# A hybrid RWKV-7 and attention layer on 8 cores: key blocks stored singly, T fetched ahead of raw weights, two slabs cut inside a residual, GpSimd given a quarter of each cut in the tail

**Profile.** How to read it: one execution, slowest core, us unless ns; L and a number is a source line. 1 busy time by engine, 2 the same in 40 slices (tenths; PEclk the granted TensorE clock), 3 DMA queues, 4 the chain that set the end, 5 groups by cost and what they waited for, 6 DMA issues and landing times.

```text
span 1222.3 us, 19610 instructions; the slowest of 8 cores (1201.0 to 1222.3 us)
## 1 busy us (share of the span) xinstructions
PE 1054.9 (86%) x8242; PEld 792.0 (65%) x8242; DVE 798.0 (65%) x1073; ACT 618.7 (51%) x711; POOL 63.6 (5%) x137
## 2 busy tenths in 40 slices
PE   5989889999799997999979889888777777667778
PEld 3867666778667785677867567666545555445566
DVE  5678543667435674346744278899777777777777
ACT  5544133542334522344322376787666666666665
POOL 0101001101020110110100100000000000000000
PEclk9799989999899998999989979999989999999978
DMA  8443632233422244222451599899999999999992
GB/s 238 136 121 105 151 115 78 70 99 106 129 71 85 78 135 113 87 59 88 124 141 36 212 335 345 300 334 347 333 342 343 337 341 342 340 337 343 334 341 103
DMA packets 71969, 246.81 MB, mean 202 GB/s; under 512 B 31653, under 2 KB 33061, under 8 KB 50117
## 3 DMA queue, kind: packets, MB, share of 16 engines
q1 hardware_dynamic: 59082, 244.77, 61.4%
q10 hardware_dynamic: 12800, 0.79, 0.7%
HBM read 240.75 MB, written 4.78 MB: 201 GB/s over the span
## 4 chain that ended last, share of the span: by engine, by line
PE 37%; DMA 33%; DVE 17%; ACT 7%; issue 3%; POOL 1%; ACTq 1%; SPq 0%; DVEq 0%; POOLq 0%
DMA raw_ring<-w_up 8%; PE bank L402 7%; DMA raw_ring<-w_down 7%; PE bank L399 7%; PE bank L449 6%; DMA raw_ring<-w_gate 6%; PE bank L403 5%; DMA raw<-w_mix 4%; DVE w_lo L1434 3%; PE bank L1450 3%; PE bank L1451 3%; DMA VT_t<-solved_scratch 2%; DVE w_lo L394 2%; DMA raw_ring<-ple_gate 2%; ACT w_hi L1430 2%
## 5 line engine op out<-in xcount | busy, mean ns | idle before, releaser
L399 PE MATMUL bank<-in_hl,w_hi 128*128 128x512 f32 x544 | 243.8, 448 | 47.1 <-DMA VT_t<-solved_scratch 27.2
L402 PE MATMUL bank<-in_hl,w_hi 128*128 128x512 f32 x544 | 232.7, 428 | 0.0
L403 PE MATMUL bank<-in_hl,w_lo 128*128 128x512 f32 x544 | 219.6, 404 | 0.0
L1434 DVE TENSOR_TENSOR w_lo<-raw_ring,w_hi 128x2048 fp32r<-128x2048 f32 x73 | 167.1, 2290 | 37.5 <-ACT w_hi L1430 37.0
L399 PEld LDWEIGHTS bank<-in_hl,w_hi 128*128 128x128 f32 x544 | 105.7, 194 | 97.4 <-DMA VT_t<-solved_scratch 28.9
L1430 ACT ACTIVATE w_hi<-raw_ring 128x2048 fp32r<-128x2048 f32 x73 | 139.5, 1912 | 52.5 <-DMA raw_ring<-w_down 19.0
L1450 PE MATMUL bank<-w_hi,hn_hl 128*128 128x512 f32 x208 | 90.8, 436 | 43.6 <-DVE w_lo L1434 43.4
L402 PEld LDWEIGHTS bank<-in_hl,w_hi 128*128 128x128 f32 x544 | 105.5, 194 | 31.0 <-issue 6.8
L403 PEld LDWEIGHTS bank<-in_hl,w_lo 128*128 128x128 f32 x544 | 105.4, 194 | 20.1
L394 DVE TENSOR_TENSOR w_lo<-raw,w_hi 128x1024 fp32r<-128x1024 f32 x70 | 92.3, 1326 | 34.4 <-ACT w_hi L388 34.0
L388 ACT ACTIVATE w_hi<-raw 128x1024 fp32r<-128x1024 f32 x70 | 73.5, 1052 | 67.9 <-DMA raw<-w_mix 67.0
(11 more groups left out here) (278 smaller groups left out, 1916.2 us busy)
## 6 DMA issues: line engine op xcount, KB each, us to landing
raw<-w_mix SPq DMA_DIRECT2D x104, 512.0 KB, 4.4
raw_ring<-w_down SPq DMA_DIRECT2D x40, 1024.0 KB, 23.6
raw_ring<-w_gate SPq DMA_DIRECT2D x39, 1024.0 KB, 23.4
raw_ring<-w_up SPq DMA_DIRECT2D x38, 1024.0 KB, 23.4
raw_ring<-w_out SPq DMA_DIRECT2D x15, 1024.0 KB, 10.2
raw_ring<-ple_gate SPq DMA_DIRECT2D x14, 1024.0 KB, 23.1
raw<-w_up SPq DMA_DIRECT2D x6, 1024.0 KB, 23.8
raw<-w_gate SPq DMA_DIRECT2D x5, 1024.0 KB, 23.1
```

What stands on the lines that cost most here:

```text
L399: nc.tensor.matmul(out, w_h, x_hi, start=start, stop=False, skip_group_check=True)
L402: nc.tensor.matmul(out, w_h, x_lo, start=False, stop=False, skip_group_check=True)
L403: return nc.tensor.matmul(out, w_l, x_hi, start=False, stop=stop, skip_group_check=True)
L1434: nc.vector.tensor_tensor(lo_slot(n), raw_slot(n), hi_slot(n).bitcast(F32), ALU.subtract).then_inc(lo_ready, 1)
```

**Starting point.**

| | us |
|---|---|
| median of 3 runs | 1229.49 (1229.17 to 1231.46) |
| the profiled execution | 1224.1 |
| its span on core 0, the slowest | 1222.3 |
| the other cores | 1201.0 to 1221.8 |
| TensorE, VectorE, ScalarE, GpSimd busy | 1054.9, 798.0, 618.7, 63.6 |

**Computes.**

```python
u = rmsnorm(h, attn_norm_g) @ w_in
y_rwkv = rwkv7_mix(u_rwkv, ...)      # token shift, LoRAs, a scan over tokens
y_fox  = fox_mix(u_fox, ...)         # causal attention with a forget-gate bias
h = h + concatenate([y_rwkv, y_fox]) @ w_out
hn = rmsnorm(h, ffn_norm_g)
h = h + (silu(hn @ w_gate) * (hn @ w_up)) @ w_down
e = rmsnorm(p @ ple_proj, ple_norm_g)
gate = sigmoid(rmsnorm(h, ple_gate_norm_g) @ ple_gate_w + ple_gate_b)
h = h + gate * e
```

**Modification.** There are five parts. Key blocks are stored singly: each of the eight 16x16-block places is sent from `M_t` by a transfer of its own, four on SP and four on ScalarE (`store_key_block`, at slot 4), straight into the layout that the solve wants, and one transfer takes the whole (128 KB). The solve's place moves from slot 14 to 12. T is fetched ahead of the raw slab and V behind it; slab 8 is rounded and subtracted at later slots. In the head, the sum of squares is multiplied in the middle of LoRA slab 3, and slab 3's subtraction stands between the additions. In a residual two slabs are cut inside it. And from tail slab 3 on, VectorE subtracts 1536 columns and GpSimd the last 512 (`subtract_last_block`); TensorE's last product of a slab and the next load of its slot wait for GpSimd as well.

```diff
 LARGE = [s for s, kind in enumerate(GROUP_ORDER) if kind[0] not in "RQ"]
 
 
-round_at = lambda s: (2, 9) if s in (2, 5) else (0, 8)
-subtract_at = lambda s: (10, 13) if s in (2, 5) else (3, 10)
+round_at = lambda s: (2, 9) if s in (2, 5) else (12, 14) if s == 8 else (0, 8)
+subtract_at = lambda s: (10, 13) if s in (2, 5) else (13, 15) if s == 8 else (3, 10)
...
-SOLVE_SLOT, SOLVE_RATE = 14, 3
-TAKE_SLOT, RETURN_SLOT = 9, 32
+SOLVE_SLOT, SOLVE_RATE = 12, 3
+STORE_SLOT, RETURN_SLOT = 4, 32
 X_SLOTS, D_SLOTS = (43, 51), (48, 54)
 CHAIN_SLOTS = [*range(57, 64), 72, *range(80, 96)]
...
 
 
     def block_in_keys(hb):
-        row = 2 * NC * CH
-        return bass.AP(keys_dram, SB * hb * row + SB * hb % CH, [[CH, 2 * NC], [row, SB], [1, SB]])
+        return bass.AP(keys_dram, SB * hb * SB * SB, [[SB, SB], [SB * SB, 2 * NC], [1, SB]])
+
+    def store_key_block(eng, hb):
+        eng.dma_start(block_in_keys(hb), all_keys[of_block(hb), :, SB * hb % CH:SB * hb % CH + SB]
+                      ).then_inc(S("keys_stored"), 16)
 
     def block_in_solved(hb):
...
-        if st == TAKE_SLOT:
-            act.wait_ge(S("keys_stored"), 32 * (g + 1))
+        if st == STORE_SLOT:
+            act.wait_ge(S("M_ready"), GRAM_PIECES * g + 3)
             for hb in range(1, P // SB, 2):
-                act.dma_start(block_t[of_block(hb)], block_in_keys(hb)).then_inc(S("blocks_landed"), 16)
+                store_key_block(act, hb)
         if st == RETURN_SLOT:
             act.wait_ge(S("blocks_solved"), 2 * g + 2)
-                dve.wait_ge(S("blocks_landed"), 128 * (g + 1))
+                dve.wait_ge(S("blocks_landed"), 16 * (g + 1))
             else:
                 dve.wait_ge(S("solve_step"), 28 * g + 2 * j - 2)
...
+            after(sp, S("last_block_ready"), pool_cuts(n - RING))
         sp.dma_start(raw_slot(n), slab_source(n)).then_inc(slab_landed[n % RING], 16)
...
 
+    FIRST_SHARED = 3
+    pool_cuts = lambda n: n - FIRST_SHARED + 1
+    own_part = lambda n: slice(0, SLAB if n < FIRST_SHARED else SLAB - WIDE)
+
     def subtract_tail_slab(dve, n):
+        part = own_part(n)
         dve.wait_ge(hi_ready, cut_count(n))
-        nc.vector.tensor_tensor(lo_slot(n), raw_slot(n), hi_slot(n).bitcast(F32), ALU.subtract
+        nc.vector.tensor_tensor(lo_slot(n)[:, part], raw_slot(n)[:, part], hi_slot(n)[:, part].bitcast(F32), ALU.subtract
                                 ).then_inc(lo_ready, 1)
+
+    def subtract_last_block(pool, n):
+        part = slice(SLAB - WIDE, SLAB)
+        pool.wait_ge(hi_ready, cut_count(n))
+        nc.gpsimd.tensor_tensor(lo_slot(n)[:, part], raw_slot(n)[:, part], hi_slot(n)[:, part].bitcast(F32), ALU.subtract
+                                ).then_inc(S("last_block_ready"), 1)
 
 
...
         nc.tensor.matmul(bank[:], both_parts(x), hi_slot(n)[:, cols], start=start, stop=False, skip_group_check=True)
+        if block == N_WIDE - 1:
+            after(nc.tensor, S("last_block_ready"), pool_cuts(n))
         return nc.tensor.matmul(bank[:], both_parts(x), lo_slot(n)[:, cols], start=False, stop=stop,
                                 skip_group_check=True)
...
             nc.scalar.activation(sums_stage[:, c, :], psum[c][:], ACT.Copy).then_inc(S("sums_staged_act"), 1)
+        round_tail_slab(act, slab + 2)
         for k in range(QUARTERS):
             act.wait_ge(S("hn_scaled"), QUARTERS * w + k + 1)
             nc.scalar.activation(hn_hl[:, quarter(k), 0, :], scaled_t[:, quarter(k), :], ACT.Copy
                                  ).then_inc(S("hn_hi_ready"), 1)
             if k == 1:
-                round_tail_slab(act, slab + 2)
+                round_tail_slab(act, slab + 3)
         nc.scalar.activation(square_t[:], h_t[:], ACT.Square).then_inc(S("h_squared"), 1)
 
...
         low(0)
+        subtract_tail_slab(dve, slab + 2)
+        low(1)
         scaled(2)
-        low(1)
-        subtract_tail_slab(dve, slab + 2)
+        subtract_tail_slab(dve, slab + 3)
+        low(2)
         scaled(3)
-        low(2)
         low(3)
 
 
...
             def store_keys(g):
-                for half in range(2):
-                    sp.wait_ge(S("M_ready"), GRAM_PIECES * g + 2 * half + 1)
-                    sp.dma_start(keys_dram.ap()[:, NC * half:NC * (half + 1), :], all_keys[:, NC * half:NC * (half + 1), :]
-                                 ).then_inc(S("keys_stored"), 16)
+                sp.wait_ge(S("M_ready"), GRAM_PIECES * g + 3)
+                for hb in range(0, P // SB, 2):
+                    store_key_block(sp, hb)
 
 
             def take_blocks(g):
-                sp.wait_ge(S("keys_stored"), 32 * (g + 1))
-                for hb in range(0, P // SB, 2):
-                    sp.dma_start(block_t[of_block(hb)], block_in_keys(hb)).then_inc(S("blocks_landed"), 16)
+                sp.wait_ge(S("keys_stored"), 128 * (g + 1))
+                sp.dma_start(block_t[:].rearrange("p r c -> p (r c)"), keys_dram.ap()).then_inc(S("blocks_landed"), 16)
 
 
...
-            def fetch_solved(g):
+            def fetch_T(g):
                 sp.wait_ge(S("solved_stored"), 128 * (g + 1))
+                sp.dma_start(T_t, solved_dram.ap()[:, 2 * NC:]).then_inc(S("T_landed"), 16)
+
+            def fetch_V(g):
                 back = solved_dram.ap()
-                sp.dma_start(T_t, back[:, 2 * NC:]).then_inc(S("T_landed"), 16)
                 sp.dma_start(V_t[:, NC:], back[:, NC:2 * NC]).then_inc(S("V_landed"), 16)
                 for upper in range(2):
...
                         store_solved(g)
+                        fetch_T(g)
                     if slab_of(g, s) + 3 < IN_SLABS:
                         load_slab(sp, slab_of(g, s) + 3, between=(lambda: take_blocks(g)) if s == 6 else None)
                     elif s == 6:
                         take_blocks(g)
                     if s == 7:
-                        fetch_solved(g)
+                        fetch_V(g)
                     if s == 6:
                         sp.dma_start(g2_t[:], d["g2"][g]).then_inc(S("g2_landed"), 16)
...
             for n in range(LORA_SLABS):
-                if n == LORA_SLABS - 1:
-                    pe_norm_x(pe)
-                multiply_slab(pe, n, bank=lora_bank[n], width=lora_width(n),
+                def norm_at_half(kt):
+                    if n == LORA_SLABS - 1 and kt == HALF:
+                        pe_norm_x(pe)
+                multiply_slab(pe, n, side=norm_at_half, bank=lora_bank[n], width=lora_width(n),
                               input_ready=(lambda kt: pe.wait_ge(S("in_ready"), kt + 1)) if n == 0 else None)
 
...
             round_slab(act, 3)
+            round_slab(act, 4)
             act.wait_ge(S("norm_summed"), NORM_X)
             rsqrt(act, rstd_x[:], aux[:], scale=1.0 / D_MODEL, bias=cb(CB_RMS)).then_inc(S("norm_ready"), 1)
             table(act, SIGMOID)
-            round_slab(act, 4)
             act_arrival_lora(act, 0)
             round_slab(act, 5)
...
             add_squares(3, 0, 12, 2)
+            subtract_slab(dve, 3, halves=(0,))
             add_squares(4, 2, 14, 2)
+            subtract_slab(dve, 3, halves=(1,))
             add_squares(5, 0, 2, 2)
             add_squares(6, 0, 1, 1)
-            subtract_slab(dve, 3)
             nc.vector.tensor_scalar(q_gain[:], gain_of("q_g"), HD ** -0.5, None, ALU.mult).then_inc(S("q_gain_ready"), 1)
             dve.wait_ge(S("ones_landed"), 32)
             dve.wait_ge(S("consts_landed"), 32)
             dve.wait_ge(S("q_gain_ready"), 1)
+            subtract_slab(dve, 4)
             dve.wait_ge(S("norm_ready"), NORM_X)
-            subtract_slab(dve, 4)
             dve_arrival_lora(dve, 0)
             dve_arrival_lora(dve, 1)
...
                 pool_attention(pool, s, kt, last)
+            for n in range(FIRST_SHARED, N_SLABS):
+                subtract_last_block(pool, n)
 
 
 
```

**Estimate beforehand.** TensorE's holes for T bound mixing, DMA the tail's middle. Mixing −17.1, head −1.4, quarter +4, residual −3 and end +0.5 gave −17.0 us: 1229.5 to 1212.5, given as 1213 (own range 1206 to 1220; wider range 1199 to 1224).

**Outcome.** Faster: a run takes 1.4% less time than it did.

The changed kernel took 1213.07 us (median of four runs, 1210.93 to 1214.23), the kernel before beside it 1229.96: a ratio of 0.9859, interval 0.9842 to 0.9877. The forecast was 1213. That the two agree so closely is partly luck, as the stages show. The table is worked out from the two profiled executions (1224.1 and 1213.6 us), as a mean over the eight cores: the time of ScalarE's first rounding of a tail slab, of VectorE's first copy to `sums_stage` in each residual, and of the last instruction; the last columns are their differences.

A forecast was written before the change was run, and what follows sets the result against it.

The forecast's parts named there:

- Key blocks: Mixing: storing key blocks singly starts the four groups' solves earlier by 5.7, 0.8, 2.0 and 1.4 us.
- A solve starts 7.0 us after the rounding: ... earlier by 5.7: Mixing: 4.5 us for stores plus 2.5 for the take; group 0's solve starts at 131.3 instead of 137.02.
- The evacuation behind 12 steps: Mixing: slab 6's bank evacuated some 2.8 us later against the solve's start; a 0.9 us wait, free before a longer T wait.
- T ahead of raw weights: Mixing: T lands in 4.4 instead of 6.2 us, 1.8 us a group (0 to 2.5), with V just making its step.
- That pays where TensorE waits for u_t: Head: slab 4 starts up to 2.9 us earlier, paying at TensorE's 1.38 us wait at 74.52; −1.4 us (0 to −3).
- the +4 at the start: Tail, 16 slabs up to the first residual: GpSimd's quarter adds 0.51 us a slab, taken as +4 us (0 to +8).
- −3: Tail, first residual: cutting two slabs inside it regains 3 us of the 4.6 of transfer lost (−4.6 to +2.8).
- ten cuts at +0.51: Tail's end: +5.1 us from GpSimd's quarter against two cuts of 2.29 us made before the norm; +0.5 us (−5 to +6).
- do not disturb each other: Rival, 12%: VectorE and GpSimd run side by side in the tail, so its first 16 slabs cost nothing; 1203 us.
- mixing halves: Rival, 21%: mixing gains only 8.5 us, as V becomes the next wait or the eight stores are slow; 1221 us.
- doesn't do what it says: Rival, 4%: in mixing no solve starts earlier and V is waited for as T was; 1230 us.
- slower than the transfers: Rival, 8%: in the tail VectorE and GpSimd take 3.2 us a slab against a transfer's 3.07; 1235 us.

The follow-up runs named there:

- T ahead alone: Kernel before with only T fetched ahead of the raw slab and V behind it (slab 8's roundings later with it): 1215.87 us against 1226.95, ratio 0.9933.
- the old keys: Changed kernel with keys the old way: two stores of 256 KB, eight gathers, solve from slot 14 on; 1215.76 us, 0.9914 to the kernel before.
- slot 11: Changed kernel with VectorE alone in the tail and the solve at slot 11, all 14 steps ahead of slab 6's evacuation; 1202.54 us, 0.9753 to the kernel before.
- the quarter in the middle alone: Changed kernel with GpSimd's quarter of each cut from slab 24 to 148 only; 1205.01 us, 0.9777 to the kernel before.

**Why the prediction was right or wrong.**

The direction and the time were right, and so was the kind of each large step; three terms were mis-sized, and one gain came at another place. The misses partly cancel: the terms add up to 17.0 us, the two profiles differ by 11.8, so that the medians differ by 16.9 is partly luck. The mixing stages, mean over eight cores and four groups, from VectorE's first copy of M:

```
us                       to T's issue  T's landing  on to X's copy     sum
before                          25.16         6.39            2.81   34.36
T ahead alone                   24.80         4.81            2.63   32.24
keys in two stores, else after  24.47         5.01            2.66   32.14
solve at slot 14, else after    24.04         5.13            2.63   31.80
after                           23.47         5.13            2.18   30.79
```

The five kernels that differ from the change in the tail alone have sums of 30.6 to 31.5, so a row is sure to about half a microsecond.

**Key blocks** (9.9 us booked, 5 to 6 measured). Over eight cores and four groups it is 4.6 us from the first store to the take's issue (4.5 booked), and 3.75 from there to the take's landing instead of 2.5. ScalarE's first store goes out 0.6 us ahead of the rounding's end, about when M's third copy is done, so a solve starts 7.6 us after the rounding and not 7.0. The step that failed is "A solve starts 7.0 us after the rounding: ... earlier by 5.7": group 0 of core 0, with a wait of 7.17 us in the earlier trace rows, is no typical core; the mean of eight cores for this wait is 4.78. From the first copy of M the solves start 2.1, 1.8, 1.5 and 1.3 us earlier than before, 6.7 together, where I had 9.9.

**The evacuation behind 12 steps** I had only booked as a possible cost. It seems to carry most of the keys' gain. With single stores and slot 14 the solves start 0.5 us and T's issue comes 0.57 us later than in the change, both still within what the five kernels show; but 1.0 of the 1.35 us a group between the change and the old keys is gone, and TensorE's waits for bank and T together are 16.2 us, near the 17.6 with the old keys and far from the 11.6 of the change. Nearly half of that 1.0 lies behind T's landing (2.63 us to X's copy, against 1.9 to 2.2 in the five): TensorE's idle time is one hole of 4.0 us in the mean there, and two shorter ones in the change, and the clock is lower for longer behind the long one (next paragraph). The wait for the bank that I gave at 0.9 us a group is about 0.7 (u_t, 2.8 us over four groups), and a longer wait for T (2.2 us a group) followed it, as I said; at slot 11 it is longer than what the wait for T lost. Slot 12 with the old stores was not run, so the two edits' shares are not split further.

**T ahead of raw weights** (7.2 us booked, 8.5 measured). A landing is 1.58 us shorter, where I had 1.8; V did make its step (0.2 us of waiting in the mean). The rest I had left out: the time from T's landing to X's copy fell too, from 2.81 to 2.63 us with T ahead alone and to 2.18 in the change. TensorE is not granted its full clock at once behind a long hole. The kernel before, behind its hole of 6.89 us, and the change, behind its one of 2.90 (columns as in the earlier trace rows, the clock third from the end):

```profile
304.00:308.00 4.00, 4.00 (x19) 3.22 (x18) 3.00 (x6) 0.00 (x0) 0.00 (x0) 1.00 0.67 66
316.00:320.00 4.00, 4.00 (x72) 3.50 (x72) 1.36 (x2) 1.89 (x3) 0.00 (x0) 0.65 0.68 222
320.00:324.00 4.00, 4.00 (x101) 3.31 (x101) 0.69 (x1) 0.14 (x1) 0.00 (x0) 1.00 0.11 45
```

```profile
303.00:306.00 3.00, 3.00 (x67) 2.44 (x68) 0.00 (x0) 0.52 (x2) 0.00 (x0) 0.53 0.90 292
306.00:310.00 4.00, 4.00 (x37) 3.05 (x36) 2.46 (x3) 2.46 (x4) 0.00 (x0) 0.93 0.12 28
```

In both, some 3.4 of the ten microseconds behind the hole are at 1.2 GHz, so this pair shows that the clock falls, but no difference. The mean over eight cores and four groups does: 4.8 of the ten microseconds behind a hole are at 1.2 GHz before, where the holes are 6.1 us long, and 2.4 after, where they are 2.2. The mean granted clock of eight cores from 100 to 650 us is 0.971 before and 0.983 after. The Trainium skill's rule on a transfer's fixed cost ("SBUF — State Buffer", section "The DMA setup-cost knee (why "@ 1 MiB" ≠ asymptote)") would have T land in an estimated 3.2 us; the measured 4.8 stands.

**Head** (1.4 booked, 2.0 measured): the earlier start of slab 4 was right; the step that failed is "That pays where TensorE waits for u_t", as it pays at slab 4's own first product, by 2.3 us of waiting for its low part.

**Tail** (+1.5 booked, +4.0 measured). The turns and the +4 at the start were right (+2.9 between the two profiles, +4 to +5 on one chip). The second cut is worth 2 to 5 us in the middle and 3 to 4 at the end, where I had 3 and 4.6. Two steps failed. One is the residual's "−3", which left the quarter out: between the two profiles the stretch from the first residual to the second became only 0.5 us shorter. In the 40 us behind the first residual's first copy the DMA share (mean of eight cores) is 0.87 to 0.90 with VectorE alone and one cut, and 0.96 to 0.98 with two; with the quarter it is 0.79 with one cut and 0.84 to 0.87 with two. So the second cut gives the transfers some 3 us of 40, as I said, and the quarter takes as much or more away there; from slab 24 on it costs nothing, as the quarter in the middle alone shows. The other is the end's "ten cuts at +0.51": the quarter cost 6 us there and not 5.1. VectorE's cuts start 2.20 us apart alone and 2.76 with the quarter, so ten of them are 5.6, and its scaled products, whose inputs both lie in SBUF, also wait for GpSimd (at the end of core 0 they are 1.79 and 1.65 us long, and 0.69 each before); how the 6 us divide is not shown:

```profile
1176.29 1.79 DVE L1687 TENSOR_TENSOR scaled_t<-z_t,e_t 128x512 f32<-128x512 f32 x1
1178.11 1.65 DVE L1689 TENSOR_TENSOR scaled_t<-scaled_t,h_t 128x512 f32<-128x512 f32 x1
```

Of the rivals, "do not disturb each other" fell with the rows of 2.83 us; "mixing halves" and "doesn't do what it says" with T's holes; "slower than the transfers" did not come about at 512 columns and did at 1024.

The kernel with the change's other parts and VectorE alone in the tail beats both kernels, 1201.86 us at 0.9799, and with slot 11 1202.54 at 0.9753; these two are not told apart.

**What to carry to other kernels.**

Two engines that take turns at a resource add their times: before work is split between them, look for one row in which both run at once, and compare it with the same work alone. A hole of the engine that sets the pace costs more than its length if its clock comes back late. And a term that rests on one core's row is worth a look at the other cores: here the mean of eight showed two thirds of the figure. Kernels whose stage is the same tell how far a stage's time can be trusted: here that was 2 to 3 us.

**What was not expected of the hardware.**

The turn-taking reaches small instructions: VectorE's 128x256 with both inputs in SBUF went from 0.42 to 2.63 us beside GpSimd's 128x1024, while one with an input in PSUM stayed at 0.41. And eight stores in runs of 64 bytes landed fast, in 2.0 to 2.3 us, quicker than the 3.2 of the gathers.

The time at the lower clock grows with the length of the hole ahead of it. Over the kernels here (all but the one with half of each cut on GpSimd), the time at 1.2 GHz in the ten microseconds behind a hole for T is 0.06 us in the mean for the 53 holes of under 1 us, 0.96 for the 64 of 1 to 2, 3.1 for the 84 of 2 to 3, 4.8 for the 62 of 3 to 4, and 5.0 for the 121 longer ones.
